# Second attention: transposes one round later, the products with the values two

**Trace summary.** How to read it: one execution, slowest core, us unless ns; L and a number is a source line. 1 busy time by engine, 2 the same in 40 slices (tenths; PEclk the granted TensorE clock), 3 DMA queues, 4 the chain that set the end, 5 groups by cost and what they waited for, 6 DMA issues and landing times.

```text
span 2962.9 us, 34964 instructions
## 1 busy us (share of the span) xinstructions
PE 2593.6 (88%) x12817; PEld 2186.3 (74%) x12817; DVE 2000.3 (68%) x4322; ACT 1097.3 (37%) x2272; POOL 419.3 (14%) x325
## 2 busy tenths in 40 slices
PE   4897568968767899999999999899999798978887
PEld 3555347958667899999999999788887576644445
DVE  5664476888899799989999776444443346655543
ACT  3434422427445433333333333322222234334432
POOL 0110000000112222234444331000000000000000
PEclk8999789979889999999999999999999899999999
DMA  6220162335578999989998665133333133100001
GB/s 227 92 82 1 36 234 72 99 127 192 192 246 283 320 314 318 322 301 310 311 310 298 240 245 190 56 93 100 99 93 93 54 100 96 35 8 15 15 15 43
DMA packets 174683, 464.94 MB, mean 157 GB/s; under 512 B 14513, under 2 KB 77489, under 8 KB 172593
## 3 DMA queue, kind: packets, MB, share of 16 engines
q1 hardware_dynamic: 122096, 284.43, 29.2%
q0 software_dynamic: 36864, 134.23, 12.7%
q10 hardware_dynamic: 15552, 44.05, 3.9%
HBM read 425.95 MB, written 36.70 MB: 156 GB/s over the span
## 4 chain that ended last, share of the span: by engine, by line
PE 68%; DVE 21%; ACT 5%; DMA 3%; issue 3%; ACTq 0%; DVEq 0%; SPq 0%
PE banks L734 57%; PE banks L848 4%; DVE weights_r L1135 2%; DVE small L1273 2%; DVE act_f L1384 2%; PE banks L777 1%; DMA ring_mem<-in_ada_w 1%; DVE root_mem L1379 1%; PE banks L1085 1%; ACT arena L1759 1%; DVE arena_r L1135 1%; DVE arena L1475 1%; DVE arena L1486 1%; PE banks L837 1%; PE banks L939 1%
## 5 line engine op out<-in xcount | busy, mean ns | idle before, releaser
L734 PE MATMUL banks<-act_r,weights_r 128*128 128x512 f32 (+1 forms) x6408 | 1365.6, 373 | 98.8 <-DVE weights_r L1135 58.8
L734 PEld LDWEIGHTS banks<-act_r,weights_r 128*128 128x128 f32 x6408 | 1183.5, 192 | 257.2 <-issue 70.8
L1135 DVE TENSOR_TENSOR weights_r<-ring_mem,weights_r 128x512 fp32r<-128x512 f32 x597 | 398.7, 711 | 360.4 <-ACT weights_r L1720 359.9
L734 PE MATMUL banks<-arena_r 128*128 128x384 f32 x3072 | 549.3, 337 | 15.6 <-DVE arena_r L1135 15.6
L734 PEld LDWEIGHTS banks<-arena_r 128*128 128x128 f32 x3072 | 534.9, 188 | 24.9 <-DVE arena_r L1135 21.9
L1720 ACT ACTIVATE weights_r<-ring_mem 128x512 fp32r<-128x512 f32 x597 | 340.5, 620 | 327.6 <-PE banks L734 303.6
L1720 ACT ACTIVATE arena_r<-arena 128x512 fp32r<-128x512 f32 x272 | 151.1, 619 | 210.9 <-PE banks L734 208.2
L1759 ACT ACTIVATE arena<-banks 128x512 f32<-128x512 f32 (+3 forms) x260 | 134.7, 530 | 213.8 <-PE banks L734 110.7
L1135 DVE TENSOR_TENSOR arena_r<-arena,arena_r 128x512 fp32r<-128x512 f32 x272 | 182.5, 729 | 19.2 <-ACT arena_r L1720 16.3
L1539 DVE SCALAR_TENSOR_TENSOR res<-banks,mod,res 128x384 f32<-128x384 f32 x256 | 144.6, 617 | 66.8 <-PE banks L734 66.5
L1273 DVE TENSOR_REDUCE small<-banks 128x1 f32<-128x128 f32 (+3 forms) x176 | 84.6, 486 | 140.4 <-PE banks L1086 110.8
(11 more groups left out here) (217 smaller groups left out, 2717.4 us busy)
## 6 DMA issues: line engine op xcount, KB each, us to landing
ring_mem<-in_peer_u SPq DMA_DIRECT2D x128, 512.0 KB, 6.5
arena<-in_peer_v SPq DMA_DIRECT2D x128, 512.0 KB, 5.4
ring_mem<-in_a_w_in SPq DMA_DIRECT2D x64, 512.0 KB, 3.5
ring_mem<-in_ada_w SPq DMA_DIRECT2D x48, 512.0 KB, 4.6
gates_scratch<-arena ACTq DMA_DIRECT2D x12, 2048.0 KB, 7.3
arena<-gates_scratch SPq DMA_DIRECT2D x32, 768.0 KB, 11.4
gelus_scratch<-arena ACTq DMA_DIRECT2D x48, 192.0 KB, 1.9
sq_mem<-gelus_scratch ACTq DMA_DIRECT2D x48, 192.0 KB, 6.1
```

The costliest lines, as they stand in the source:

```text
L734: last = e.matmul(out_, a, b, start=start and n == 0, stop=stop and n == len(pairs) - 1)
L1135: last = e.tensor_tensor(lo, src[:, piece], hi.bitcast(F32), ALU.subtract)
```

**Starting point.**

- time, median of 3 runs: 2960.63 us (2957.94 to 2962.29)
- the profiled execution: own time: 2964.7 us
- the profiled execution: span: 2962.9 us
- TensorE (PE) busy over the span: 2593.6 us, 88%
- VectorE (DVE) busy over the span: 2000.3 us, 68%
- ScalarE (ACT) busy over the span: 1097.3 us, 37%
- window 2630 to 2680 us: PE, DVE, ACT busy: 42.41, 24.06, 19.23 of 50 us
- window 2830 to 2880 us: PE, DVE, ACT busy: 40.99, 26.70, 21.25 of 50 us
- first and last closing matmul of a head's product (L1105): 2567.0 and 2883.9 us

**Computes.**

```python
s_s = jnp.einsum('bqgid,bqgnld->bqginl', qr, kg) * scale          # branch 0
p_s = masked_softmax(s_s, m_s)
o_s = jnp.einsum('bqginl,bqgnld->bqgid', p_s, vg)
s_w = jnp.einsum('bqgid,bkgd->bqgik', qr, kw) * scale             # branch 1
p_w = masked_softmax(s_w, m_w)
o_w = jnp.einsum('bqgik,bkgd->bqgid', p_w, vw)
out = g[..., 0:1] * o_c + g[..., 1:2] * o_s + g[..., 2:3] * o_w   # o_c: compressed keys
...
y = o.reshape(B, S, ATTN_D) * jax.nn.silu(z)
return x + y @ w_out
```

**Change tried.**

`skew` gets the argument `order`, the stages that a round takes first; the others follow in rising order. With an empty `order` it gives the same list as before. In the second attention the transposes and their copies are stage 3 instead of 2, the product with the values is a stage of its own, 4, and z with its gating is stage 5 instead of 3. The round takes the stages in the order 0, 4, 1, 2, 3, 5: the scores of task t, then the product of the head that ended with task t - 4, then the transposes of task t - 3. The two kinds of small tasks ("meet", "turn") have nothing beyond stage 1.

```diff
-def skew(depths):
+def skew(depths, order=()):
+
 
     n, deepest = len(depths), max(depths)
     for t in range(n + deepest):
-        for task in range(min(t, n - 1), max(-1, t - deepest), -1):
-            if t - task < depths[task]:
-                yield task, t - task
+        for s in (*order, *(s for s in range(deepest) if s not in order)):
+            if 0 <= t - s < n and s < depths[t - s]:
+                yield t - s, s
...
         def nsa_depth(task):
             if task[0] in ("meet", "turn"):
-                return 3 if task[0] == "meet" else 2
-            return 4 if task[1:] == (1, TB - 1, 1) else 3
+                return 2
+            return 4 if task[2:] != (TB - 1, 1) else 6 if task[1] else 5
...
-            for t, s in skew([nsa_depth(x) for x in NSA_TASKS]):
+            for t, s in skew([nsa_depth(x) for x in NSA_TASKS], order=(0, 4)):
...
-                elif s == 2:
+                elif s == 3:
                     w.wait_ge(*at("probs", key))
                     b = bank(("turn", key), (("turn_copy_v", "turn_copy_a")[br], key))
                     p = probs2_mem[probs2_ring.of(key)]
                     for kb in range(qb + 1):
                         last = e.transpose(b[:, kb * P:(kb + 1) * P], p[:, kb * P:(kb + 1) * P], ident)
                     last.then_inc(*up("turned", key))
-                    if (qb, br) != (TB - 1, 1):
-                        continue
+                elif s == 4:
                     b = bank(("nsa", c), ("gated_z", c), hold=True) if j == 0 else bank_of(("nsa", c))
...
-                elif s == 3:
+                elif s == 5:
                     n = first["b_z"] + c
...
-                elif s == 2:
+                elif s == 3:
                     if br == 0:
                         copy_turned(key, turned2_mem[:, 0], qb, out_before(c, j))
-                else:
+                elif s == 5:
                     weights_to(first["b_z"] + c + AHEAD + 1)
...
-                elif s == 2 and br == 1:
+                elif s == 3 and br == 1:
                     copy_turned(key, turned2_mem[:, 1], qb, out_before(c, j))
-                elif s == 3:
+                elif s == 5:
                     weights_to(first["b_z"] + c + AHEAD + 1)
```

**Outcome.** Run time went down by 0.51%.

The changed kernel takes 2945.92 us (median of 10 runs, 2942.64 to 2953.37) against 2962.84 us for the kernel before beside it: 16.9 us less, a ratio of 0.9949 with a 95% interval of 0.9938 to 0.9960. The profiled execution took 2946.86 us; its span is 2945.1 us against 2962.9 us.

The account below looks back on a forecast made before the run. VectorE, working each head's eight tasks in order, was taken as the limit between products. Moved work of 1.09 us plus 0.2 us made 1.3 us for each of 15 heads, 19 us: 2942 us, between 2929 and 2954 us.

Parts of the forecast that it names:

- The direction: Whole kernel: faster by over 0.2% with chance 0.88, within 0.2% 0.08, slower 0.04.
- the limit: Second attention: VectorE, working a head's eight tasks through in order, is the real limit between two products.
- the mechanism: Second attention: VectorE lacks work during the product; one row maximum and one scaling move under it, 1.09 us a head.
- the size per head: Second attention: 1.3 us saved for each of 15 heads, 19 us.
- A later transpose only hides VectorE's delay, and gives time only where VectorE gets work that it lacked.: Second attention: transposes wait on VectorE; 49.5 us of TensorE waits are the most the change could give back.
- 1.09 us of VectorE's work moves under the product.: Each second-attention head: one row maximum, 0.419 us, and one scaling, 0.667 us, move under the product with the values.
- 0.2 us more, as the first scores behind the product need not be waited for.: VectorE behind each head's product: no wait for first scores, estimated at 0.2 us, half of a row maximum.
- The other side: VectorE and ScalarE queues: 128 tasks each pay 0.1 us for younger transposes; no gain, 13 us, 2973 us; slower: chance 0.04.

**Why the prediction was right, and where it missed.**

The forecast was 2942 us, 19 us less; measured were 2946 us, 16.9 us less. The direction, the limit and the mechanism held; the size per head was too large, other terms were not forecast, and the work was put in the wrong gap. That the total came so near is in part luck: the mechanism as forecast gave 12.7 us, and terms that nobody forecast made up the rest.

**Main cause.** The product of a head waits for ScalarE's copy of its last transposes, and that copy stands in ScalarE's queue behind an exponential, which waits for a row maximum on VectorE. VectorE is the limit between two products, and whatever it does behind that row maximum is hidden. Setting the product one round later, behind the scores of one task more, lets it do a further row maximum (0.42 us) and a further scaling there. That move alone, with the transposes left where they were, took the kernel to 2946.07 us, a ratio of 0.9948, against 0.9949 for the whole change. The part of the change that moves the transposes earned nothing on balance: alone, it had the kernel at 2971.81 us, 9.5 us slower (ratio 1.0033).

**"A later transpose only hides VectorE's delay, and gives time only where VectorE gets work that it lacked."** Right for the steady heads (seventh to fifteenth): with only the transposes later, the transposes' waits fell from 31.1 to 24.1 us over the attention, and such a head took 17.08 us against 17.03 us. It was not worked out for the heads among the small tasks (the compressed branch's scores and softmax, and the transposes of its probabilities): there, with every product counted at its usual 4.33 us up to the closing matmuls, the third to fifth head took 66.6 us with the transposes alone later, against 71.4 us before. What this gained was lost again in the first head and in longer products.

**"1.09 us of VectorE's work moves under the product."** The work was right (2744.65 to 2745.71 us at one product, 1.06 us), the place not. VectorE still stands through most of the product: in one go 6.61 us before and 5.47 us after. The work went into the gap ahead of the product, while ScalarE takes the last exponential and copies; only its last 0.33 us reached into the product, which started at 2745.38 us. And one term was left out: with the transposes a round later, the exponential ahead of the last copy is of 256 columns instead of 128, 0.47 us against 0.37 us on ScalarE. With the product alone moved that term is away, and a head saved 1.0 us; with the whole change 0.85 us.

**"0.2 us more, as the first scores behind the product need not be waited for."** Mis-sized: I find nothing of it. Before, VectorE stood for 0.72 us from the product's end to the next row maximum. After, it stands for 0.30 us, makes a copy and stands for 0.41 us more, so again 0.71 us, and the row maximum starts 1.00 us behind the product. So a head saved 0.85 us where 1.3 us was forecast; over 15 heads that is 12.7 us, not 19 us.

**What brought the sum near all the same.** The profiled attention saved 20.0 us, 7.3 us more than that. The first head lost 3.7 us (25.8 to 29.5 us), which was not foreseen: a compressed softmax on VectorE had stood behind all the copies of the first head, and a round later one copy stood behind it. With that softmax two tasks later the wait went from 5.44 to 0.29 us. So the other heads gave 11.0 us beyond the steady saving. Of this, 5.5 us is the length of products: beyond the usual 4.33 us from first matmul to closing ones, the 15 later heads' products took 11.3 us before and 5.9 us after. The other 5.5 us lies in the third to fifth head, among the small tasks (4.8 us beyond the steady saving), and in the last head (1.5 us), less 0.7 us in the second and sixth. The 4.8 us go with the transposes: with products counted at their usual length, these three heads took 71.4 us before, 68.6 us with the product alone later, 66.6 us with the transposes alone later and 64.0 us with both. Some of it can be seen directly: the last transposes ahead of the third head's product waited 5.85 us before, 5.84 us with the product alone later, and 4.43 and 4.44 us in the two kernels with later transposes. Why products run longer in one kernel than in another stays open.

**The other side: each of 128 tasks pays 0.1 us for younger transposes.** It did not happen. Even with the transposes alone later a steady head took 17.08 us against 17.03 us.

**What to carry to other kernels.**

Where several engines walk one list in order, find the instruction that the next large piece really depends on, through every queue it passes, and count what the limiting engine gets done behind it; move the large piece so that this grows. The waits of the engine that is not the limit can be slack, and their sum can stay the same while time is gained or fall while it is lost. After a shift by rounds, look at each rare, long task in the list: it may now stand ahead of a copy that it used to follow.

**What the runs showed of the hardware.**

The same sixteen-matmul product took 4.3 us from its first row to its closing matmuls at full clock, and between 5.7 and 7.3 us where the granted clock was lower. The view by stretch has the span, busy time of PE, PEld, DVE, ACT and POOL, then the granted clock. Of the kernel before, the tenth head's product, and the twelfth head's at full clock:

```profile
2752.85:2760.19 7.34, 7.34 (x16) 3.11 (x17) 0.00 (x0) 0.00 (x0) 0.00 (x0) 0.59 0.01 2
...
2795.59:2799.91 4.32, 4.32 (x16) 2.09 (x17) 0.00 (x0) 0.00 (x0) 0.00 (x0) 1.00 0.00 0
```

And one product of the kernel with only the transposes later:

```profile
2830.59:2836.60 6.01, 6.01 (x16) 2.72 (x17) 0.00 (x0) 0.00 (x0) 0.00 (x0) 0.72 0.00 0
```

A granted clock of 0.59 or 0.72 is a mix of the two levels, 1.2 and 2.4 GHz, in one stretch. A head whose product ran long took 1.7 us more (23.60 against 21.89 us). The mean granted clock over the attention was 0.96 before, 0.97 after, 0.98 with the product alone later and 0.93 with the transposes alone later.

TensorE had waited just ahead of nearly every product. Among the steady heads, seventh to fifteenth, the product was long in none of nine where it had waited 0.72 us (product alone later), in three of nine with 1.21 us (before), in four of 27 with 1.74 us (the changed kernel twice and the one with the small task moved), and in four of nine with 2.23 us (transposes alone later). So the share does not simply rise with the wait, heads with the same wait came out either way, and one long product, the third head's with the product alone later (6.05 us to its closing matmuls), had no wait recorded directly ahead of it. The Trainium skill, page "TensorE: Matmul & The Clock Gate", Part 1, says that the gate on the array's clock is set by how busy the engine has recently been; the traces fit that only loosely, and no run here varied the wait alone. What decides which product runs long stays open.
